# Hybrid mLSTM / retention block with expert FFN: forget gate ahead of the input gate, decay products apart from the gate chain

### What does this kernel compute?

```python
def mlstm_heads(q, k, v, i_pre, f_pre):
    k = k * (dk ** -0.5)
    log_f = jax.nn.log_sigmoid(f_pre)
    log_i = i_pre
    b = jnp.cumsum(log_f, axis=-1)
    ...
    d_log = b[..., :, None] - b[..., None, :] + log_i[..., None, :]
    d_log = jnp.where(causal, d_log, -jnp.inf)
    inter_log = b + m_prev[..., None]
    m_t = jnp.maximum(inter_log, jnp.max(d_log, axis=-1))
    w_inter = jnp.exp(inter_log - m_t)
    s = jnp.einsum('bhncd,bhnjd->bhncj', q, k) * jnp.exp(d_log - m_t[..., None])
    ...
    return num / jnp.maximum(jnp.abs(den), jnp.exp(-m_t))[..., None]

def retention_heads(q, k, v):
    ...
    s = jnp.einsum('bhncd,bhnjd->bhncj', q, k) * decay_intra[None, :, None]
    ...
    return inner + cross

def mixer_sublayer(h, norm_w, w_in, gate_bias, m_norm_w, r_norm_w, w_out):
    a = rmsnorm(h, norm_w)
    ...
    proj = (a @ w_in).astype(F32)
    ...
    out_m = merge_heads(head_norm(jax.nn.sigmoid(split_heads(mo, M_HEADS)) * h_m, m_norm_w))
    ...
    out_r = merge_heads(jax.nn.silu(split_heads(rg, R_HEADS)) * head_norm(ret, r_norm_w))
    y = jnp.concatenate([out_m, out_r], axis=-1)[:, PAD:].astype(h.dtype)
    return y @ w_out

def peer_ffn(x, w_query, sub_keys, w_down, w_up):
    # 8 heads: top 16 of 128 x 128 product keys, 16 experts a head and token
    ...
    u = jnp.take(w_down, eidx, axis=0)
    act = jax.nn.gelu(jnp.einsum('thkd,td->thk', u, xb).astype(F32), approximate=False)
    vv = jnp.take(w_up, eidx, axis=0)
    return jnp.einsum('thk,thkd->td', (gate * act).astype(xb.dtype), vv)
...
    for l in range(DEPTH):
        h = h + mixer_sublayer(h, norm1_w[l], w_in[l], gate_bias[l], m_norm_w[l], r_norm_w[l], w_out[l])
        h = h + peer_ffn(rmsnorm(h, norm2_w[l]), peer_w_query[l], peer_sub_keys[l], peer_w_down[l], peer_w_up[l])
    return rmsnorm(h, final_norm_w)[:, N_META:]
```

### What was edited?

VectorE scales, biases and takes the absolute value of the forget gate first, then does the input gate. The two retention products (`decayed`) leave their place ahead of the log gates: the first follows the running maximum, the second comes behind the own rows. The sum `g_up` is made ahead of the own rows, which get a semaphore of their own (`own_up`) and one more copy. GpSimd's two decay products wait for `g_an` and `g_up`. TensorE spreads the norms between the retention scores of the two waves, and ScalarE makes the last two row norms between the copies of the two waves. The low parts 3 and 4 move behind the denominators and between the low parts of the probabilities. The first part of the diff, left out here, only names `own_up`.

```diff
--- before.py
+++ after.py
...
@@ -392,7 +392,10 @@
             pool.wait_ge(r_read, 1)
             pool.wait_ge(decay_loaded, 32)
             pool.wait_ge(k_turned, RH)
+            pool.wait_ge(g_an, 1)
             for w in range(WAVES):
+                if w == 1:
+                    pool.wait_ge(g_up, 1)
                 at = Q * (1 - w)
                 nc.gpsimd.tensor_tensor(dr[:, w, :], decay[:, at:at + TOK], r_bc[:, :], ALU.mult).then_inc(dr_ready, 1)
 
@@ -509,10 +512,11 @@
                     nc.scalar.copy(qp_rows[:, w, half * 512:(half + 1) * 512], ps[:, QP_BANK[w] + half, :]).then_inc(qp_act, 1)
             act.wait_ge(qt_done, 2)
             nc.scalar.copy(q_t[:, 1, :, :, :].rearrange("p c a q -> p (c a q)"), ps[:, 6, 0:2 * P]).then_inc(qt_ready, 1)
-            for n in range(3, KT):
-                act.wait_ge(summed, n - 2)
-                row_norm(X_ORDER[n])
             for w in range(WAVES):
+                if w == 1:
+                    for n in range(3, KT):
+                        act.wait_ge(summed, n - 2)
+                        row_norm(X_ORDER[n])
                 for b in range(2):
                     act.wait_ge(qpt_done, 2 * w + b + 1)
                     nc.scalar.copy(qpt_h[:, 4 * b:4 * b + 4, w, :], ps[:, QPT_BANK[w] + b, :].rearrange("p (k n) -> p k n", n=P)).then_inc(qpt_hi, 1)
@@ -762,10 +766,11 @@
             dve.wait_ge(g_added, 1)
             dve.wait_ge(r_read, 1)
             dve.wait_ge(table_loaded, 48)
-            link(nc.vector.tensor_tensor(g_rows[:, 0:2, :], g_rows[:, 0:2, :], r_bc[0:MH, :].unsqueeze(1).broadcast_to([MH, 2, TOK]), ALU.mult))
-            nc.vector.tensor_scalar(gi, gi, vecs[0:MH, V_BIAS:V_BIAS + 1], None, ALU.add)
+            link(nc.vector.tensor_tensor(gf, gf, r_bc[0:MH, :], ALU.mult))
             link(nc.vector.tensor_scalar(gf, gf, vecs[0:MH, V_BIAS + 1:V_BIAS + 2], None, ALU.add))
             nc.vector.scalar_tensor_tensor(gt, gf, -1.0, gf, ALU.mult, ALU.min).then_inc(g_an, 1)
+            link(nc.vector.tensor_tensor(gi, gi, r_bc[0:MH, :], ALU.mult))
+            nc.vector.tensor_scalar(gi, gi, vecs[0:MH, V_BIAS:V_BIAS + 1], None, ALU.add)
 
             def decayed(w):
                 dve.wait_ge(rs_done, w + 1)
@@ -773,8 +778,6 @@
                 b = RS_BANK[w]
                 nc.vector.tensor_tensor(halves(pr[:, w, :]), ps[:, b:b + 2, 0:HALF], halves(dr[:, w, :]), ALU.mult).then_inc(pr_ready, 1)
 
-            decayed(0)
-            decayed(1)
             dve.wait_ge(g_ln, 1)
             link(nc.vector.scalar_tensor_tensor(gf, gf, 0.0, gt, ALU.min, ALU.subtract))
             link(nc.vector.tensor_tensor(gf, gf, live, ALU.mult))
@@ -784,14 +787,17 @@
             link(nc.vector.tensor_tensor(gi, gi, gt, ALU.subtract))
             link(nc.vector.tensor_tensor(gi, gi, live, ALU.mult))
             link(nc.vector.tensor_tensor_scan(gf, one, gi, 0.0, ALU.mult, ALU.max))
+            decayed(0)
+            dve.wait_ge(log_ready, 1)
+            step(nc.vector.tensor_copy(own_rows[:, 1, :], gt[:, OWN]))
+            behind()
+            nc.vector.tensor_tensor(gt, gi, log_r[:, :], ALU.add).then_inc(g_up, 1)
             nc.vector.tensor_copy(own_rows[:, 0, :], gf[:, OWN])
-            link(nc.vector.tensor_tensor(own_rows[:, 1, :], gf[:, OWN], gt[:, OWN], ALU.add))
+            link(nc.vector.tensor_tensor(own_rows[:, 1, :], gf[:, OWN], own_rows[:, 1, :], ALU.add))
             own_m = g_rows[:, 1, 0:4 * P].rearrange("p (j h q) -> p j h q", h=HEADS, q=Q)
             nc.vector.tensor_tensor(own_m, own_rows[:, :, :].rearrange("p k (w q) -> p (k w) q", q=Q).unsqueeze(2).broadcast_to([MH, 4, HEADS, Q]),
-                                    gconst[:, TOK:TOK + P].rearrange("p (h q) -> p h q", q=Q).unsqueeze(1).broadcast_to([MH, 4, HEADS, Q]), ALU.mult)
-            dve.wait_ge(log_ready, 1)
-            nc.vector.tensor_tensor(gt, gi, log_r[:, :], ALU.add).then_inc(g_up, 1)
-
+                                    gconst[:, TOK:TOK + P].rearrange("p (h q) -> p h q", q=Q).unsqueeze(1).broadcast_to([MH, 4, HEADS, Q]), ALU.mult).then_inc(own_up, 1)
+            decayed(1)
             low_rows(1)
 
 
@@ -800,8 +806,7 @@
                 at = C_CUT + Q * (1 - w)
                 nc.vector.scalar_tensor_tensor(w_own[:, w, :], ps[:, 5, OWN0 - HALF:HALF], neg_m[:, w:w + 1], consts[:, at:at + NQ],
                                                ALU.add, ALU.add).then_inc(cut_done, 1)
-            for n in range(2, KT):
-                low_rows(n)
+            low_rows(2)
             for w in range(WAVES):
                 dve.wait_ge(s_done, w + 1)
                 dve.wait_ge(wt_ready, w + 1)
@@ -831,7 +836,9 @@
                 link(nc.vector.reciprocal(t_w[:, w, :], t_w[:, w, :]))
                 nc.vector.tensor_tensor(silu[:, w, :], silu[:, w, :], t_w[:, w, P:2 * P], ALU.mult).then_inc(t_ready, 1)
 
+            low_rows(3)
             low_probs(0)
+            low_rows(4)
             low_probs(1)
             gate_values(0)
             gate_values(1)
@@ -1145,6 +1152,11 @@
                         ins = nc.tensor.matmul(ps[tile32(h), RS_BANK[w] + c, 0:HALF], own_query(1, h, w), krot[:, h, c * HALF:(c + 1) * HALF],
                                                start=True, stop=True)
                 ins.then_inc(rs_done, 1)
+                if w == 0:
+                    pe.wait_ge(rstd_ready, KT)
+                    pe.wait_ge(qpt_lo, 2)
+                    spread_norms(0)
+                    spread_norms(1)
 
 
             def token_scores(w):
@@ -1156,10 +1168,6 @@
                                     k == 0, k == KD - 1)
                 ins.then_inc(s_done, 1)
 
-            pe.wait_ge(rstd_ready, KT)
-            pe.wait_ge(qpt_lo, 2)
-            spread_norms(0)
-            spread_norms(1)
             token_scores(0)
             pe.wait_ge(r_read, 1)
             token_scores(1)
@@ -1167,6 +1175,7 @@
             pe.wait_ge(g_up, 1)
             for c in range(2):
                 nc.tensor.matmul(ps[:, 4 + c, 0:HALF], gconst[:, TOK:TOK + P], g_rows[:, 2, c * HALF:(c + 1) * HALF], start=True, stop=True)
+            pe.wait_ge(own_up, 1)
             for j in range(4):
                 ins = nc.tensor.matmul(ps[:, 5, 300 + j:301 + j], g_rows[:, 1, j * P:(j + 1) * P], gconst[:, TOK - 1:TOK], start=True, stop=True)
             ins.then_inc(u_done, 1)
```

More of the change, by code:

```diff
@@ L256, in mixer_peer_kernel @@
             sem(n) for n in ("rstd_ready", "k_done", "g_mm", "k_turned", "r_mm", "r_read", "q_done", "qm_ready", "qr_ready", "qt_done", "qt_ready"))
-        g_copied, g_added, g_an, g_ln, log_ready, g_up, dr_ready, qp_done, qp_act, qpt_done, qpt_hi, qpt_lo = (
-            sem(n) for n in ("g_copied", "g_added", "g_an", "g_ln", "log_ready", "g_up", "dr_ready", "qp_done", "qp_act", "qpt_done", "qpt_hi", "qpt_lo"))
+        g_copied, g_added, g_an, g_ln, log_ready, g_up, own_up, dr_ready, qp_done, qp_act, qpt_done, qpt_hi, qpt_lo = (
+            sem(n) for n in ("g_copied", "g_added", "g_an", "g_ln", "log_ready", "g_up", "own_up", "dr_ready", "qp_done", "qp_act", "qpt_done", "qpt_hi", "qpt_lo"))
         rs_done, pr_ready, s_done, u_done, m_ready, cut_done, wt_ready, pm_ready, o_done, o_read, t_ready = (
```

### What does the profiler show before the change?

How to read it: one execution, slowest core, us unless ns; L and a number is a source line. 1 busy time by engine, 2 the same in 40 slices (tenths; PEclk the granted TensorE clock), 3 DMA queues, 4 the chain that set the end, 5 groups by cost and what they waited for, 6 DMA issues and landing times.

```text
span 349.8 us, 5645 instructions; the slowest of 8 cores (342.9 to 349.8 us)
## 1 busy us (share of the span) xinstructions
PE 215.2 (62%) x2288; PEld 137.2 (39%) x2288; DVE 187.8 (54%) x425; ACT 113.3 (32%) x294; POOL 92.4 (26%) x84
## 2 busy tenths in 40 slices
PE   1999989969999998568228533357333332333233
PEld 1998625965897895246005200035010000000001
DVE  1667935878623285154974883444795433442450
ACT  2653617414300327032152234222345122112223
POOL 1541000400100015632252524463226433532000
PEclk9999999987999999858657655557555555555555
DMA  7899999999999038999999999999999999999990
GB/s 161 256 212 319 336 327 323 303 336 323 342 307 309 35 122 218 315 339 332 334 334 324 340 332 342 331 334 336 326 335 321 331 331 319 347 326 321 338 315 25
DMA packets 21803, 103.69 MB, mean 296 GB/s; under 512 B 2540, under 2 KB 3692, under 8 KB 13840
## 3 DMA queue, kind: packets, MB, share of 16 engines
q0 software_dynamic: 9504, 67.11, 57.4%
q1 hardware_dynamic: 12272, 36.21, 33.5%
HBM read 103.05 MB, written 0.26 MB: 295 GB/s over the span
## 4 chain that ended last, share of the span: by engine, by line
DMA 53%; PE 21%; DVE 12%; SPq 5%; ACT 4%; issue 3%; POOL 1%; POOLq 0%; PEldq 0%
DMA rows_o<-in_w_experts,eidx 18%; DMA rows_v<-in_w_experts,eidx 15%; DMA rows_o<-in_w_experts,last_idx 8%; DMA xr<-in_x_rows 5%; DMA rows_x<-in_w_experts,eidx 5%; PE ps L1031 4%; PE ps L1276 4%; SPq L313 3%; PE ps L1179 3%; DMA xt_raw<-in_x_turned 3%; PE ps L1312 2%; PE ps L1228 1%; DVE rows_v L969 1%; PE ps L1251 1%; PE ps L1298 1%
## 5 line engine op out<-in xcount | busy, mean ns | idle before, releaser
L616 ACT ACTIVATE acts<-dots,stat 128x1 f32<-128x1 f32 x64 | 18.9, 295 | 123.9 <-DVE rows_v L969 42.1
L969 DVE SCALAR_TENSOR_TENSOR rows_v<-rows_v,hgd 128x1024 f32<-128x1024 f32 x24 | 29.4, 1230 | 37.9 <-DMA rows_v<-in_w_experts,eidx 37.8
L1312 PE MATMUL ps<-rows_v,diag 128*32 128x256 f32 x192 | 23.4, 592 | 35.9 <-ACT diag L621 35.9
L1312 PE MATMUL ps<-rows_o,diag 128*32 128x256 f32 x168 | 21.5, 607 | 38.1 <-ACT diag L621 37.8
L422 POOL DMA_INDIRECT rows_v<-in_w_experts,eidx x24 | 30.6, 1276 | 43.5 <-PE ps L1312 30.4
L969 DVE SCALAR_TENSOR_TENSOR rows_o<-rows_o,hgd 128x1024 f32<-128x1024 f32 x21 | 25.5, 1225 | 26.0 <-DMA rows_o<-in_w_experts,eidx 25.7
L422 POOL DMA_INDIRECT rows_o<-in_w_experts,eidx x20 | 22.2, 1108 | 28.0 <-PE ps L1312 23.9
L1312 PE MATMUL ps<-rows_x,diag 128*32 128x256 f32 x96 | 12.3, 602 | 26.3 <-ACT diag L621 24.8
L1312 PEld LDWEIGHTS ps<-rows_v,diag 128*32 128x32 f32 x192 | 5.0, 137 | 53.1 <-ACT diag L621 51.7
L1312 PEld LDWEIGHTS ps<-rows_o,diag 128*32 128x32 f32 x168 | 4.2, 136 | 54.6 <-ACT diag L621 54.5
L969 DVE SCALAR_TENSOR_TENSOR rows_x<-rows_x,hgd 128x1024 f32<-128x1024 f32 x12 | 14.7, 1230 | 19.8 <-DMA rows_x<-in_w_experts,eidx 19.8
(11 more groups left out here) (234 smaller groups left out, 525.8 us busy)
## 6 DMA issues: line engine op xcount, KB each, us to landing
wb<-in_w_blocks SPq DMA_DIRECT2D x44, 512.0 KB, 16.3
xt_raw<-in_x_turned SPq DMA_DIRECT2D x8, 272.0 KB, 6.5
wk_raw<-in_wk_chunks SPq DMA_DIRECT2D x8, 256.0 KB, 4.7
xr<-in_x_rows SPq DMA_DIRECT2D x4, 512.0 KB, 19.2
wx<-in_w_blocks SPq DMA_DIRECT2D x4, 512.0 KB, 19.1
wy<-in_w_blocks SPq DMA_DIRECT2D x4, 512.0 KB, 9.3
rope<-in_rope SPq DMA_DIRECT2D x1, 544.0 KB, 8.1
rows_v<-in_w_experts,eidx POOLq DMA_INDIRECT x24, 30.1
```

Source lines behind the costliest of these rows:

```text
L616: link(nc.scalar.activation(acts[:, u, k:k + 1], dots[:, u, k:k + 1], ACT.Gelu, scale=norm2[:, u // 2:u // 2 + 1]))
L969: nc.vector.scalar_tensor_tensor(ring(n)[:, 0, :], ring(n)[:, 0, :], 1.0, hgd[:, w, :], ALU.mult, ALU.mult, accum_out=dots[:, u, k:k + 1]) ...
L1312: ins = nc.tensor.matmul(ps[tile32(a), w, 0:QUARTER], diag[:, n % DRING, :], ring(n)[:, 1, a * QUARTER:(a + 1) * QUARTER], start=False, st ...
```

### How fast was the old version?

| | before |
|---|---|
| time, median of 3 runs | 352.75 us (352.45 to 353.13) |
| profiled execution, own time | 351.57 us |
| its span, slowest core (core 2) | 349.8 us |
| spans of the 8 cores | 342.9 to 349.8 us |
| granted clock of the cores, mean | 0.727 to 0.755 |
| busy: TensorE, VectorE, ScalarE, GpSimd | 215.2, 187.8, 113.3, 92.4 us |
| DMA | 103.69 MB, mean 296 GB/s |
| chain that ended last, by engine | DMA 53%, PE 21%, DVE 12%, SPq 5%, ACT 4% |

### Faster or slower?

The edit saved 0.69% of the run time.

The changed kernel takes 350.65 us, median of 6 runs (349.49 to 350.93), the kernel before 352.6 us, median of 6 (352.01 to 353.13). The ratio is 0.9931, 95% interval 0.9905 to 0.9958, which makes 2.4 us (the medians of all runs lie 2.0 us apart). It is faster, but by less than 1%; 5.2 us were forecast, 345.9 to 350.3 us was the range, and 350.65 us lies outside it. Runs that were disturbed on one die are left out of the ratio.

A forecast was written before the change was run, and what follows sets the result against it. Bound by VectorE's gate chain, then TensorE: gap 2.7 us, output gates 2.5 us and small gate matmuls 0.5 us sum to 5.7 us, cut to 5.2 us for the low parts; predicted 347.5 us, range 345.9 to 350.3.

The forecast's parts named there:

- The gate chain: VectorE's chain up to the gate broadcast: net about 3.9 us earlier, its sum near 71.9 us, before TensorE needs it at 73.
- Closing the gap and keeping the clock: TensorE before the gate broadcast: gap of 2.7 us closes, output gates 2.5 us shorter, small gate matmuls perhaps 0.5 us.
- The low parts: VectorE's low parts, now nearer to their readers: a little taken off the gain, from 5.7 us to 5.2 us.
- The gathers behind start sooner by the same: Expert gathers behind the gates: they start sooner by the 5.7 us won before, and their length stays.
- The forecast's other case: TensorE behind the small matmuls: only the gap closes, the clock still falls, about 350 us; chance one in five.

### Why was the prediction wrong, and which of its steps held?

**The main cause.** The change closes a gap of TensorE and keeps its clock up, and where nothing else comes in this is worth 5 to 6 us. In the measurement, 42 of 48 core spans of the changed kernel ran at a third value of the granted clock, 0.81, as their mean clock below 0.715 tells; in the profiled run this began on six cores about 40 us after their first matmul, on two after 63 us. The stretch from the first gate matmul to the first expert gather took 51.8 us on four of these cores and 53.0 us on the two that fell to 0.50 besides; on a core of the same kernel without 0.81 it took 45.1 us, and in the kernel before, with no core at 0.81 there, 48.4 us on six cores and 46.8 us on two. So in this stretch 3.3 us were won and 6.7 to 7.9 us lost again. Ahead of it the 96 score matmuls took 13.61 us in the place of 12.28 us. On another chip both kinds stood in one execution of the changed kernel: 53.1 us on cores 0 and 1, 45.1 us on cores 4 to 7. In the measurement whole core spans of the changed kernel averaged 346.3 us with the 0.81 and 336.6 us without it.

By these figures alone the change would have gained nothing. It still measured 2.4 us less (ratio 0.9931; medians 352.6 and 350.65 us). The two traces differ in two more places, by more than the change explains. The mean over the eight cores from the first gather to the end is 224.1 us in the trace before and 222.3 us in the trace after, 1.8 us less; on another chip it is 221.6 us with the gap put back and 221.4 us in the changed kernel. And the gate chain started 2.2 us sooner (60.2 to 58.0 us), of which about 1 us is the change's, as said next. Where the other 3.0 us of these come from (1.8 and about 1.2 us) is open.

**The gate chain: right.** The forecast had it 2.9 us shorter, and about 1 us sooner in its start. From the first multiply to the sum it went from 13.87 us to 11.23 us, 2.6 us less. Its start can be compared where both orders ran on one chip: with the old order and the gap filled by matmuls the mean over the cores was 58.5 us and 58.1 us on two chips, in the changed kernel 57.8 us and 56.9 us, so 0.7 and 1.3 us sooner. The forecast had TensorE wait no longer, and it did not: the gate matmuls follow the scores at once.

**Closing the gap and keeping the clock: right, and it is the gain.** With 2.7 us of idle time put back in the changed kernel, the time without cores at 0.81 was 345.88 us, that of the kernel before 345.7 us and that of the change 340.48 us, all on one chip. So the whole gain hangs on the gap (the middle figure is of 4 runs, the first of 2). On two more chips runs without such cores gained 5.9 us (349.36 to 343.44 us) and 5.8 us (344.93 to 339.13 us); 5.2 us were forecast. The parts: the gap 2.7 us; the first output gates from 6.15 to 3.59 us, 2.6 us; and the small gate matmuls from 2.66 to 1.90 us, 0.8 us. They make 6.1 us. The forecast had 2.7, 2.5 and 0.5 us.

**The low parts (parts of the token rows that VectorE makes): the wrong sign.** The forecast took half a microsecond off for their new place, as a cost. It is a condition of the gain. With two of them put back ahead of the denominators, TensorE waited 1.8 us for the weighted scores, and the first gather came 1.8 us later after the gate matmuls. In the kernel before with its gap only filled, by 22 matmuls whose result is overwritten, the clock stayed up as well, but the gain was 1.4 to 1.6 us: the stretch to the first gather took 46.7 us, because TensorE then waited 1.5 us for VectorE behind three low parts.

**The step that failed.** The forecast carried the 5.7 us won at the gap through to the gathers: "The gathers behind start sooner by the same". This took for granted that TensorE keeps the clock that the trace before shows from 85 to 125 us. All eight cores of that trace were at 1.00 there, and no row argued for it to be otherwise; but cores 2 and 3 of the same trace went to 0.81 from 125 us after their first matmul, and the forecast did not ask what that value was: it put its cost at nothing. The runs showed 6.7 us for it in this stretch, 7.9 us with the fall to 0.50 that came on top on two cores, and the first gather came at 123.4 us, mean of the eight cores, against 122.2 us before, 1.2 us later and not sooner. The forecast's other case, that the clock still falls behind the small gate matmuls and the time is about 350 us, came near the time by luck: on two of eight cores it did fall to 0.50 for 3.4 us although there was no gap, for a reason that is open (5.48 us for the first output gates of core 0), but the larger loss is the 0.81 from about 53 us on the trace's scale.

**What is not settled.** Does the change bring the 0.81 about, or the chip? Neither alone. Further runs were made on three more chips, of the kernel before, of the changed one, and of three kernels between them: the gap put back, the gap filled, the low parts put back. Of core spans with a mean clock below 0.715 there were:

| | with the gap (before, gap put back) | without it (after, gap filled, low parts back) |
|---|---|---|
| chip of the measurement | 0 of 8 (the one trace) | 42 of 48 |
| second chip | 68 of 216 | 2 of 80 |
| third chip | 6 of 88 | 53 of 112 |
| fourth chip | 46 of 192 | 0 of 144 |

Spans of one execution are not independent. By executions with at least one such core it is 21 of 27 with the gap against 1 of 10 on the second chip, 3 of 11 against 12 of 14 on the third, and 18 of 24 against 0 of 18 on the fourth. (Three more spans without the gap on the third chip, of 0.716 to 0.719 and 346.8 to 348.1 us, look like it too.) On two chips it is more frequent with the gap, on one without it. With the gap put back, six profiled cores went to 0.81 at 72 to 76 us after their first matmul, a few microseconds after the clock had come back from 0.50. Without it, they went at about 40 us or at 63 to 66 us, and in both sorts some went late, from 119 us on, where it costs little. The one at 40 us, about 53 us on core 0's scale, comes before the first instruction that the change moves on that core's TensorE (55.7 us), so nothing that this core had done differently can have caused it; why the kernel without the gap meets it more often on the third chip is open. How the first chip treats the kernel before beyond its one trace (two cores at 0.81, late) is open as well.

The Trainium skill, in "TensorE: Matmul & The Clock Gate", Part 1, tells of a peak-current limiter that takes a whole die to 13/16 of the clock once a third core of the die runs dense matmuls. The value agrees, 0.81. The extent does not agree with these traces: it came by pairs of cores, two pairs of a die at times 23 us apart, and on the fourth chip eight cores ran the changed kernel's dense part of 126 us with none of it. In these runs a kernel on all cores met the 0.81 in some executions and not in others.

### What carries over to other kernels?

A gap of TensorE can cost more than its length: here, behind 2.7 us of waiting, the first output gates and the small matmuls took another 3.3 us by the fallen clock. So the chain that feeds TensorE at such a place is worth shortening. What stands next in line must be moved along, or it takes half of this back (1.5 to 1.8 us for the low parts). Before a forecast on all cores, look at every value of the granted clock in the trace, on every core, and give the one below full speed a price and a chance of its own. Compare kernels by cores of like mean clock, or by runs without a core at 0.81 in its dense part: over all runs the median of this change was 0.6% better in the measurement, 2.7% and 2.9% better on two other chips and 0.9% worse on a third, while runs without such a core gained 5.2 to 5.9 us on all three chips that showed them. Cut the span into stretches and compare each: here the mean spans of two traces differed by 0.7 us, but 3.8 us were lost in the middle and 4.4 us won at the two ends, and not all of that by the change.

### What did the runs show of the hardware that was not expected?

- The granted clock of 0.81 begins for two cores together (0 and 1, 2 and 3, 4 and 5, 6 and 7), within 3.0 us of each other by each core's own first matmul, at times that are not the same for all pairs: 39 to 41 us after the first matmul for six cores of one run, and 63.3 us for the two others.
- Its price depends on the work: the 96 score matmuls of 128x272, whose weight loads keep the loading side busy all the time, took 12.28 us at 1.00 and 13.61 us at 0.81 (11% more; both figures from the changed kernel's first trace), and 64 matmuls of 128x256 with weights of 32 columns went from 3.59 to 4.34 us (21% more).
- Beside a GpSimd product of 128x544 VectorE's instructions on 4 partitions were not all slowed alike: a multiply of two tiles with 0.5 us of overlap took 0.70 us, as it does alone; the add of a scalar that followed took 1.48 us where the like of it alone took 0.49 us; and the multiply that spreads the own rows took 1.72 us where it had taken 0.68 us. The Trainium skill, "GPSIMD Engine Reference", Specifications, says that the two engines share SBUF interfaces and contend where VectorE has two inputs in SBUF or runs in a 2-port perf mode. The third has two inputs and agrees (1.72 us); the first has two as well and shows no delay in its short overlap (0.70 us); the second has one, and no trace here shows its mode.
